# Memory norm and filter sines moved into the last MLP of block 1, with one more far weight slot

## The edit

They are loaded at the start of block 1's second layer; the norm and both sines are spread over the pieces of the last down projection, and the memory is turned before meeting 2. Two memory projections' weights are loaded before the meeting; `w3`, the skip and the decay behind it. In the filters each column sum comes one memory projection later, and the last one between the spectra of the two orders.

```diff
-MORE = 8
+MORE = 9
+SCRATCH = 4096
+ROOM = 229376
-        r = Room(nc, 16512)
+        r = Room(nc, SCRATCH + 128)
+        r = Room(nc, ROOM - 12864)
+        self.mem = r.take("mem", [P, NT, D])
+        self.featsT = r.take("featsT", [N_FEAT, T])
...
+        self.h1, self.h2, self.sine_tmp = (r.take(n, [FILT, T])[:, :] for n in ("h1", "h2", "sine_tmp"))
+        r = Room(nc, base)
@@ pe_mlp, down projection, at the start of each panel
+        if l + 1 == DEPTH and c0:
+            pe_sine(k, c0 // 3 - 1)
+def pe_sine(k, n):
+    w, src = ((k.w1, k.featsT[:, :]), (k.w2, k.h1))[n]
+    pe.wait_ge(*(k.sine.at(0) if n else k.in_filt.at("in")))
+    o = ps.take(pe, "sine", n)
+    pe.matmul(o[0:FILT, 0, 0:T], w[:, :], src, start=True, stop=True)...
+def pe_turned_memory(k):          # 16 transposes of k.mem
@@ pe_filters
-    pe_turned(k, "mem")
...
+    pe_memory(k, 0)
+    pe.wait_ge(*k.sine.at(1))
+    pe.wait_ge(*k.col_ones.at("set"))
+    pe.wait_ge(*k.in_taps.at("in"))
+    pe_taps(k, 0, 0)
+    pe_memory(k, 1)
+    pe_tap_sizes(k, 0, 0)
+    pe_taps(k, 0, 1)
+    pe_memory(k, 2)
+    pe_tap_sizes(k, 0, 1)
+    pe_taps(k, 1, 0)
+    pe_memory(k, 3)
+    pe_tap_sizes(k, 1, 0)
+    pe_taps(k, 1, 1)
     pe.wait_ge(*k.in_dft.at("in"))
     for o in range(ORD):
...
+        if o:
+            pe_tap_sizes(k, 1, 1)
         pe.wait_ge(*k.filt.at(o))
         for fc in range(4):
@@ tensor_program
+    pe_turned_memory(k)
     pe_rows(k)
     meet(k, pe, 2)
+def act_early(k, j):              # in act_mlp after piece j of the down projection
+    if j == 2:
+        a.wait_ge(*k.in_mem.at("in"))
+        ... Square of k.mem into k.x, sums into k.ss
+    if j == 6:
+        ... Sqrt
+    if j in (16, 27):
+        n = int(j > 16)
+        a.wait_ge(*k.sine_arg.at(n))
+        a.activation(h, h, ACT.Sin).then_inc(*k.sine.up(n))
+def dve_early(k, j):              # in dve_mlp after piece j
+    if j == 4:
+        ... mean
+    if j == 8:
+        ... reciprocal
+    if j in (8, 10):
+        ... k.mem scaled, one half each
+    if j in (14, 25):
+        dve_sine_arg(k, n, (k.h1, k.h2)[n], k.sine_tmp)
@@ scalar_program, vector_program, before meeting 2 (and gone from the filters)
+    a.wait_ge(*k.ps.full("rows", 1).at("rows", 1))
+    act_turned(k, "mem", k.gains("mem_norm_g_2"))
+    dve_turned(k, "mem", k.gains("mem_norm_g_2"))
@@ act_filters: act_memory(k, 2 * o + q) now ahead of the magnitudes of its group
@@ sync_program
     for l in range(DEPTH):
+        if l:
+            ... loads of mem, featsT, w1, w2, vec
         sp_layer(k, l)
+    memory(0)
+    memory(1)
     sp.wait_ge(k.met.h, 4 * 2)
-    ... loads of mem, featsT, w1, w2, w3, skip, vec
+    ... loads of w3, skip
     sp.dma_start(k.decay, c["decay"])...
+    memory(2)
+    memory(3)
     sp.dma_start(k.dft[:, :, :], c["dft"])...
     sp.dma_start(k.idft, c["idft"])...
-    ... memory(0) to memory(3)
```

More of the change, by code:

```diff
@@ L230, in __init__ @@
             sem(n) for n in ("x_in", "ident_in", "rows_in", "consts1_in", "layer_vectors_in"))
-        self.in_c2, self.in_mem, self.in_filt, self.in_decay, self.in_dft, self.in_gqa, self.in_final = (
-            sem(n) for n in ("consts2_in", "mem_in", "filter_in", "decay_in", "dft_in", "gqa_in", "final_in"))
+        self.in_c2, self.in_mem, self.in_filt, self.in_taps, self.in_decay, self.in_dft, self.in_gqa, self.in_final = (
+            sem(n) for n in ("consts2_in", "mem_in", "filter_in", "taps_in", "decay_in", "dft_in", "gqa_in", "final_in"))
         self.stored = sem("stored")
@@ L298, in memory @@
         self.rowbuf = self.xn[:, 0, 0:2 * P].rearrange("p (a b) -> p a b", a=2)
+        r = Room(nc, ROOM - 12864)
+        self.mem = r.take("mem", [P, NT, D])
+        self.featsT = r.take("featsT", [N_FEAT, T])
+        self.w1 = r.take("w1", [N_FEAT, FILT])
+        self.w2 = r.take("w2", [FILT, FILT])
+        self.vec = r.take("vec", [FILT, 3])
+        self.h1, self.h2, self.sine_tmp = (r.take(n, [FILT, T])[:, :] for n in ("h1", "h2", "sine_tmp"))
+        r = Room(nc, base)
         self.small = r.take("small", [P, 64])
@@ L379, in memory @@
         hy = r.at
-        self.featsT = r.take("featsT", [N_FEAT, T])
-        self.w1 = r.take("w1", [N_FEAT, FILT])
-        self.w2 = r.take("w2", [FILT, FILT])
         self.w3 = r.take("w3", [FILT, 4 * D_MAIN])
-        self.vec = r.take("vec", [FILT, 3])
         self.hd = r.take("hd", [P, NT, NC2])
-        self.mem = r.take("mem", [P, NT, D])
         streams = self.low[:, 0:NU, :].rearrange("p a b -> p (a b)")
@@ L390, in memory @@
         self.decay = streams[:, NT * NC2:].rearrange("p (a n) -> p a n", a=NT)
-        self.h1, self.h2 = self.cqT[0][0:FILT, 0, :], self.cqT[0][0:FILT, 1, :]
-        self.sine_tmp = self.mainT[0:FILT, 6, :]
         self.colsum = self.mainT[:, 7, 0:P]
@@ L1003, in pe_memory @@
     (pe_project if j % 2 else pe_project_T)(k, ("mem", j), ("mem", j), "mem", 256)
+def pe_sine(k, n):
+    pe, ps = k.nc.tensor, k.ps
+    w, src = ((k.w1, k.featsT[:, :]), (k.w2, k.h1))[n]
+    pe.wait_ge(*(k.sine.at(0) if n else k.in_filt.at("in")))
+    o = ps.take(pe, "sine", n)
+    pe.matmul(o[0:FILT, 0, 0:T], w[:, :], src, start=True, stop=True).then_inc(*ps.full("sine", n).up("sine", n))
+    ps.give("sine", n)
+def pe_turned_memory(k):
+    pe, ps, key = k.nc.tensor, k.ps, "mem"
+    for tt in range(NT):
+        pe.wait_ge(*k.xn_dve.at(key, tt))
+    for h in range(2):
+        o = ps.take(pe, "turn", key, h)
+        for j in range(4):
+            for tt in range(NT):
+                c = 4 * h + j
+                last = pe.transpose(o[:, j // 2, (j % 2) * T + tt * P:(j % 2) * T + tt * P + P],
+                                    k.mem[:, tt, c * P:(c + 1) * P], k.ident[:, :])
+        last.then_inc(*ps.full("turn", key, h).up("turn", key, h))
+        ps.give("turn", key, h)
@@ new lines, in pe_taps, with pe_tap_sizes @@
+def pe_taps(k, o, q):
+    pe, ps = k.nc.tensor, k.ps
+    for tt in range(NT):
+        i = ps.take(pe, "taps", o, q, tt)
+        for d in range(2):
+            at = (2 * o + d) * D_MAIN + q * 384
+            last = pe.matmul(i[:, d, 0:384], k.h2[:, tt * P:(tt + 1) * P], k.w3[:, at:at + 384], start=True, stop=True)
+        last.then_inc(*ps.full("taps", o, q, tt).up("taps", o, q, tt))
+        ps.give("taps", o, q, tt)
+def pe_tap_sizes(k, o, q):
+    pe, ps = k.nc.tensor, k.ps
+    pe.wait_ge(*k.mag.at(o, q, 1))
+    i = ps.take(pe, "norm", o, q)
+    for n in range(4):
+        last = pe.matmul(i[:, 0, 0:384], k.colsum, k.mag_t[:, n // 2, n % 2, :], start=n == 0, stop=n == 3)
+    last.then_inc(*ps.full("norm", o, q).up("norm", o, q))
+    ps.give("norm", o, q)
@@ L1035, in pe_filters @@
-    for o in range(ORD):
+        if o:
+            pe_tap_sizes(k, 1, 1)
         pe.wait_ge(*k.filt.at(o))
@@ L1812, in act_mlp @@
             act_hi(k, q + j + PIECES)
+        if l + 1 == DEPTH:
+            act_early(k, j)
 def group_end(c):
@@ L1841, in act_memory @@
         act_copy(k, key, k.mkT[j // 2][:, :, :], tiles(ps.of(*key))[:, 0:2, :], k.ring.used.at(*key))
+def act_early(k, j):
+    a = k.nc.scalar
+    if j == 2:
+        a.wait_ge(*k.in_mem.at("in"))
+        for tt in range(NT):
+            i = a.activation(k.x[:, tt, :], k.mem[:, tt, :], ACT.Square, accum_out=k.ss[:, tt:tt + 1])
+        i.then_inc(*k.sumsq.up("mem"))
+    if j == 6:
+        a.wait_ge(*k.mean.at("mem"))
+        a.activation(k.rs[:, 0:NT], k.rs[:, 0:NT], ACT.Sqrt).then_inc(*k.root.up("mem"))
+    if j in (16, 27):
+        n = int(j > 16)
+        h = (k.h1, k.h2)[n]
+        a.wait_ge(*k.sine_arg.at(n))
+        a.activation(h, h, ACT.Sin).then_inc(*k.sine.up(n))
 def act_filters(k):
     a, ps = k.nc.scalar, k.ps
[L1847 to L1854, removed]
     for o in range(ORD):
         for q in range(2):
+            act_memory(k, 2 * o + q)
             for tt in range(NT):
@@ L1862, in act_filters @@
                 a.activation(k.mag_t[:, tt], k.taps_t[:, tt], ACT.Abs).then_inc(*k.mag.up(o, q, tt))
-            act_memory(k, 2 * o + q)
     for o in range(ORD):
@@ L2612, in dve_mlp @@
             lo_piece(k, v, q + j + PIECES)
+        if l + 1 == DEPTH:
+            dve_early(k, j)
+def dve_early(k, j):
+    v = k.nc.vector
+    if j == 4:
+        v.wait_ge(*k.sumsq.at("mem"))
+        v.tensor_scalar(k.rs[:, 0:NT], k.ss[:, 0:NT], 1.0 / D, EPS, ALU.mult, ALU.add).then_inc(*k.mean.up("mem"))
+    if j == 8:
+        v.wait_ge(*k.root.at("mem"))
+        v.reciprocal(k.rs[:, 0:NT], k.rs[:, 0:NT]).then_inc(*k.vstep.up("rstd", "mem"))
+        v.wait_ge(*k.vstep.at("rstd", "mem"))
+    if j in (8, 10):
+        tt = j // 2 - 4
+        v.tensor_scalar(k.mem[:, tt, :], k.mem[:, tt, :], k.rs[:, tt:tt + 1], None, ALU.mult).then_inc(*k.xn_dve.up("mem", tt))
+    if j in (14, 25):
+        n = int(j > 14)
+        dve_sine_arg(k, n, (k.h1, k.h2)[n], k.sine_tmp)
 def dve_copy(k, key, dst, src, full):
@@ L2641, in dve_filters @@
```

(26 more changed lines are left out.)

## The computation

```python
# end of block 1
x = x + jnp.square(jax.nn.relu(h2 @ w_up[l])) @ w_down[l]
# block 2
mem_n = rms_norm_2(mem, mem_norm_g)              # (256, 1024)
# filters of layer 0
h = jnp.sin(fr * (feats @ w1 + b1))              # (256, 33) @ (33, 64)
h = jnp.sin(fr * (h @ w2 + b2))                  # (256, 64)
h = (h @ w3).reshape(L, HY_ORDER, 2, D_MAIN)     # 2 x 2 x 768 columns
h = h * jnp.exp(-t * jnp.abs(deltas))
h = h / (jnp.sum(jnp.abs(h), axis=(0, 2), keepdims=True) + 1e-6)
k_fft = jnp.fft.rfft(k_taps, axis=0)
# each layer of block 2
mk, mv = jnp.split(mem_n @ w_kv, 2, axis=-1)
h = h + jnp.concatenate([main, cross], axis=-1) @ w_out[i]
h = h + expert_choice_ffn(rms_norm_2(h, ffn_norm_g[i]), ...)
```

## Where the time went without the edit

| | |
|---|---|
| time, median of 3 runs | 2020.9 us (2020.89 to 2021.59) |
| profiled execution: its time, its span | 2023.09 us, 2021.9 us |
| TensorE, VectorE, ScalarE busy | 88%, 41%, 32% of the span |
| last add of block 1 begins | 910.32 us |
| load of the memory on the chain of waits | 913.34 us, 5.29 us long |
| column sum of group 2 ends, scaled filters of order 0 done | 963.58 us, 971.25 us |
| spectra on TensorE, then the Nyquist rows | 20.64 us, 5.26 us |
| meeting 3 over, Hyena stage begins | 1016.19 us |
| expert stages | about 1164.5 to 1540 and 1652 to 2021.9 us |

### One profiled run, no edit

One profiled execution on the slowest core, in us unless ns is written; L12 is line 12 of the kernel. 1 busy time (PEld: TensorE's weight loads), 2 busy tenths in 40 slices (PEclk: granted clock), 3 DMA queues, 4 the chain that ended last, 5 costly groups with the idle time before them and its releaser, 6 DMA issues.

```text
span 2021.9 us, 30275 instructions
## 1 busy us (share of the span) xinstructions
PE 1773.0 (88%) x13286; PEld 1307.1 (65%) x13286; DVE 825.9 (41%) x1294; ACT 641.4 (32%) x961; POOL 107.2 (5%) x102
## 2 busy tenths in 40 slices
PE   7999999999999899996998879968777888969594
PEld 6989899999989799994686543423324544424141
DVE  4688456555698466533534430100102542101011
ACT  5685345445786245422301220000001341000001
POOL 6100000006000000000001000000000000000000
PEclk9999999999999999997999989979888998989797
DMA  6443355646343355626242089999998239999995
GB/s 219 126 165 118 135 158 185 205 158 208 127 136 122 130 161 177 210 89 191 94 146 83 0 349 426 424 426 425 425 426 303 64 148 381 425 426 425 426 425 244
DMA packets 147435, 480.77 MB, mean 238 GB/s; under 512 B 6113, under 2 KB 117032, under 8 KB 122665
## 3 DMA queue, kind: packets, MB, share of 16 engines
q1 hardware_dynamic: 146025, 476.27, 62.0%
q0 software_dynamic: 864, 1.45, 0.4%
q10 hardware_dynamic: 416, 1.11, 0.2%
HBM read 477.77 MB, written 1.05 MB: 237 GB/s over the span
## 4 chain that ended last, share of the span: by engine, by line
PE 72%; DMA 12%; DVE 10%; ACT 3%; issue 1%; DVEq 0%; SPq 0%; ACTq 0%
PE psum L1365 15%; DMA ring<-in_exp_w_down 11%; PE psum L518 10%; PE psum L519 10%; PE psum L520 10%; PE psum L981 4%; PE psum L1386 3%; PE psum L1148 3%; PE psum L996 2%; PE psum L667 2%; DVE ring_lo L2103 2%; PE psum L1336 2%; PE psum L1410 1%; PE psum L1063 1%; PE psum L1043 1%
## 5 line engine op out<-in xcount | busy, mean ns | idle before, releaser
L2103 DVE TENSOR_TENSOR ring_lo<-ring,w_hi 128x1024 fp32r<-128x1024 f32 (+1 forms) x236 | 277.3, 1187 | 239.9 <-ACT w_hi L1525 239.4
L1525 ACT ACTIVATE w_hi<-ring 128x1024 fp32r<-128x1024 f32 (+3 forms) x268 | 263.6, 1001 | 291.2 <-PE psum L520 245.3
L1365 PE MATMUL psum<-more_ring,xT 128*32 128x256 f32 x2304 | 268.7, 511 | 8.8 <-DMA more_ring<-in_exp_w_up 8.6
L518 PE MATMUL psum<-xT_hi,w_hi 128*128 128x256 f32 x736 | 211.9, 288 | 4.8 <-DVE xT_lo L2145 3.1
L1365 PEld LDWEIGHTS psum<-more_ring,xT 128*32 128x32 f32 x2304 | 104.0, 117 | 162.6 <-issue 138.2
L519 PE MATMUL psum<-xT_lo,w_hi 128*128 128x256 f32 x736 | 208.1, 283 | 0.0
L520 PE MATMUL psum<-xT_hi,ring_lo 128*128 128x256 f32 x736 | 208.1, 283 | 0.0
L518 PE MATMUL psum<-x_hi,w_hi 128*128 128x256 f32 x512 | 144.7, 283 | 3.8 <-DVE x_lo L2064 3.8
L518 PEld LDWEIGHTS psum<-xT_hi,w_hi 128*128 128x128 f32 x736 | 140.9, 191 | 10.5 <-DVE xT_lo L2145 3.9
L519 PE MATMUL psum<-x_lo,w_hi 128*128 128x256 f32 x512 | 143.8, 281 | 0.0
L518 PE MATMUL psum<-hid_hi,w_hi 128*128 128x256 f32 x512 | 143.4, 280 | 0.0
(11 more groups left out here) (426 smaller groups left out, 2890.5 us busy)
## 6 DMA issues: line engine op xcount, KB each, us to landing
more_ring<-in_exp_w_gate SPq DMA_DIRECT2D x48, 1536.0 KB, 27.2
more_ring<-in_exp_w_up SPq DMA_DIRECT2D x48, 1536.0 KB, 31.7
more_ring<-in_exp_w_down SPq DMA_DIRECT2D x32, 1536.0 KB, 34.5
ring<-in_exp_w_down SPq DMA_DIRECT2D x32, 1536.0 KB, 37.3
ring<-in_w_in SPq DMA_DIRECT2D x26, 1536.0 KB, 6.7
ring<-in_w_up SPq DMA_DIRECT2D x20, 1536.0 KB, 7.1
ring<-in_w_down SPq DMA_DIRECT2D x16, 1536.0 KB, 6.9
ring<-in_exp_w_gate SPq DMA_DIRECT2D x16, 1536.0 KB, 26.6
```

The lines of the kernel that those rows point to most:

```text
L518: pe.matmul(o, w[0], x[0], start=start, stop=False, skip_group_check=shared)
L1365: last = pe.matmul(o[32 * j:32 * j + 32, b, 0:256], k.xgT[:, r0 + r, 32 * e:32 * e + 32], u[:, r, j:E_FF:3], start=r0 + r == 0, stop=r0 + ...
L1525: a.activation(hi, u, ACT.Copy).then_inc(*k.whi.up(n))
L2103: eng.tensor_tensor(lo, u, hi.bitcast(F32), ALU.subtract).then_inc(*k.wlo(n).up(n))
```

## Expected

TensorE was taken as bound by order, not work, where the change acts, and both expert stages by DMA. 2020.9 - 15 (early work) - 7.4 (slot) + 1 (stalls) = 1999.5 us, range 1993.5 to 2006.5.

## Measured

Change in run time: -0.78%.

The changed kernel takes 2007.6 us (median of 4 runs, 2005.4 to 2012.3) against 2021.2 us (2020.9 to 2024.4); the ratio is 0.9922, 95% interval 0.9902 to 0.9942, so by the ratio 15.8 us (11.7 to 19.8) faster; the plain difference of the two medians is a little under 14 us. The profiled execution took 2012.3 us with a span of 2011.1 us, the slowest of the four; its stages are therefore read one by one, not by its total.

What follows compares the result with a forecast made beforehand.

Steps and rivals of the forecast that it cites:

- transposes, copies, scaling and the meeting take 5.4 us: After block 1's end at 910.8: memory transposes, row copies, scaling and the meeting stay there, an estimated 5.4 us.
- 77 us of matrix work: Filters, before the Hyena projections: the same matrix work as before, about 77 us if the clock stays up.
- a new wait of 6.6 us: Before the second spectra: last column sum now follows the first spectra, VectorE must finish scaling; wait about 6.6 us.
- the early work is worth 15: Load, norm and sines moved under the last down projection: 16.4 us earlier, 11.7 with cold clock kept; 15 taken.
- my sum: Time of the meeting that stood at 1016.2: 910.8 + 5.4 + 77 + 6.6 = 999.8, 16.4 us earlier.
- my lower value, 11.7: Start of the Hyena projections: gain of the early work if the cold clock is kept, 11.7 us instead of 16.4.
- the first cold stretch: First filter taps and memory projection: 5.49 and 9.03 us cold against 2.77 and 7.10 later, costing 4.7 us.
- The slot brings 3.7 us in each expert stage: Both DMA-bound expert stages: one more 1.57 MB unit fetched before each, each 3.7 us shorter, 7.4 together.
- about 10 us of additions: Last down projection: five prepared pieces should hide about 10 us of additions under VectorE's and ScalarE's existing work.
- stalls cost one microsecond: Last down projection: stalls there add 1 us to the total.
- The way to slower: Nine engine hand-overs each stop weight pieces 2.8 us, 25.2 in all, slot brings nothing: 2031.1 us; chance of slower 0.04.

## Looking back

### Why the prediction was right in direction and too large

The main cause of the gain is that the memory's load and norm and both filter sines no longer stand between block 1 and the filters: the first filter matmul starts 6.43 us after block 1's last matmul instead of 24.16 (909.77 to 916.20, and 909.83 to 933.99), 17.7 us earlier. About half of that was given back before the Hyena projections. The second cause is the far slot, 3.3 us in each expert stage. With the early work alone (the changed kernel with 8 far slots) the time was 0.9944 (0.9923 to 0.9966) of the time before, with the slot alone (the kernel before with 9 far slots and the small descriptor area) 0.9964 (0.9949 to 0.9979), with both 0.9922. The forecast was 1999.5 us, 1993.5 to 2006.5; the measured median, 2007.6, lies 1.1 us above that range, while 0.9922 of the 2020.9 us known before is 2005.1, inside it.

- *Behind block 1's end transposes, copies, scaling and the meeting take 5.4 us, up to about 916.2.* Right: 916.20.
- *Then 77 us of matrix work if the clock stays up, and a new wait of 6.6 us for VectorE's scaling behind the last column sum; the early work is worth 15.* This step failed. From the first filter matmul to the Hyena projections it took 93.97 us instead of 84.48: 9.49 longer, where my sum had about 1.4 longer, a miss of 8.1. Most of the miss is the clock, which the 77 us put at nothing and the 15 that I took at 1.4 us: it fell in front of the first memory projection (10.14 us against 7.1) and in the new wait (the spectra of the second order behind it 13.46 against 10.52), 6.0 us in all. The new wait took 7.75 us, 1.2 more than forecast, and some 0.9 us is spread over smaller terms. Against the kernel before, which lost 4.7 us to the clock as well, the clock explains 1.3 of the 9.49 us and the wait 7.75.

  With 11 needless matmuls of 128x384 put into that wait, the clock stayed at 1.00 and the spectra took 10.59. In that execution the first memory projection ran at full clock too, 7.17 us, by luck, since these matmuls stand behind it, and block 1's end to the Hyena projections took 94.56 us, against 100.40 in the changed kernel and 92.3 by my sum (the meeting at 999.8, 2.3 us from it to the projections as before, less 909.8). The whole kernel's ratio there, 0.9916 (0.9884 to 0.9948), does not tell it from the changed kernel.

  The early work gave 8.2 us at the projections in the profiled execution and 9.9 in the one with 8 far slots; even my lower value, 11.7, was too high, as it reckoned with the first cold stretch but not with one in the wait that I had foreseen. The new order of the filters is not the main cause: with the old order put back the same stretch took 97.81 us, and the whole kernel's ratio was 0.9923.
- *The slot brings 3.7 us in each expert stage.* Nearly right: 3.33 and 3.26; with the slot alone 3.3 and 3.7. Its origin is as argued: the stages are held by the transfers, 415 to 419 GB/s over their whole length. An estimate from the windows' lengths and rates agrees: counted from the start of the Hyena stage, the changed kernel had moved some 1.6 and 1.8 MB more than the kernel before when the two expert stages began, about one unit of 1.57 MB.
- *VectorE and ScalarE take about 10 us of additions under the down projection, and stalls cost one microsecond.* The sizes were near, 11.2 us of additions (5.6 on each engine) and 1.5 us of cost; the origin of the cost was not stalls: no weight piece was late, but each of the two sine matmuls costs TensorE about 0.78 us. The way to slower, that every hand-over between the engines would stop the weight pieces, did not occur: TensorE was busy in all 91.30 us of that down projection.

The sum of the stages is then 8.2 for the early work, 3.3 and 3.3 for the slot, 0.3 for the attention stage between the expert stages (159.54 to 159.20 us), less 1.5 for the sines: 13.6 us, within the measured 11.7 to 19.8. The Hyena stage is left out of it, and there the cause stays open: 185.7 us in the one trace of before, 188.4 to 193.2 us in six others, one of them with the slot alone. Its VectorE time is the same in all within 0.02 us, and TensorE's clock differs (0.95 against 0.91 to 0.94). It does not fall at one place. Of the 4.55 us by which the changed kernel's stage was longer, 2.0 lie in the first matmuls of an output projection, the first line before and the second after, and 0.9 in the transposes in front of them (1.13 and 2.02 us).

```profile
1140.50 7.10 PE psum L1148 x16
...
1133.27 9.10 PE psum L1192 x16
```

With the slot alone these took 1.13 and 7.11 us as before, and two transforms ahead of them took longer instead, 13.40 and 12.28 us for 12.09 and 10.59. One trace of before cannot say whether an earlier start makes this stage colder or whether that trace was a lucky one.

The Trainium skill, "TensorE: Matmul & The Clock Gate", section "Part 1: The HAM clock gate", says that the throttled state is the default and that activity releases it. The trace agrees: after 7.7 us without a matmul the second spectra began at 0.50 and ended at 1.00, and with matmuls in between they stayed at 1.00.

### What to carry to other kernels

Work taken off a serial head moves the start of what follows, here by 17.7 us, but the engine that had been hidden behind it can become the next limit: ask of each group what fills the wait for the slower engine once a filler has been moved. Count the clock's cost for every new gap, not only the one removed, and take no saving for a warm start while a gap remains in front of it. One more prefetch slot was worth 3.3 to 3.7 us, about one unit's transfer, in each stage that is held by transfers, and of the two gains that one came closest to its forecast.

### What the runs showed of the hardware

A gap of 2.9 us on TensorE, at the meeting in front of the filters, with 3.5 us of transposes in front of it, did different things to the same instructions: the memory projection behind it took 10.14 us in the changed kernel, 8.86 with 8 far slots and with 22 needless matmuls far behind it, and 7.17 with 11 of them, at mean granted clocks of 0.70, 0.81 and 1.00. The DMA share (0.83 to 0.90) and GpSimd's work (3.8 us) under it were much the same in all four, so these do not explain it; why the clock fell in one and not in another stays open. And a float32 matmul of 128x384 took 0.65 us as the 22 ran (14.19 us), with two records for each in the trace (x44): the count of a matmul group in the trace is not the count in the source.
